# Expert tokens fetched and outputs stored by indirect row transfers in place of 0/1 products, and the next expert's first pieces ahead of the last down pieces

## The diff under test

The normalised tokens go to a DRAM tensor once (`tokens_dram`), issued by ScalarE. For each expert TensorE multiplies `sf` by a table `val` with two columns (`indices`), which yields for each of the 128 slots a token number and an output row; VectorE writes both as integers (`slots`). GpSimd fetches the 128 rows into `xg` with an indirect transfer; TensorE turns them in two groups of 4 transposes (`tokens_turned`), and they are split as before, into the other half of a doubled `xeh` and `xel`. The outputs of experts 0 to 6 go ungated to `ot` and by an indirect transfer to rows of `parts_dram`, one for each pair of token and choice; that tensor is zeroed in the dense part. During the last expert GpSimd reads it back into `yl`, and VectorE adds it, weighted, in three steps (`parts_added`). The last expert's output still goes the old way. The next expert's first `OPEN` = 4 pieces now stand ahead of the last two down pieces, and `hTh` and `hTl` are doubled. In the opening half of the router's products go ahead of the last dense piece, the tokens are multiplied by the norm's gain before the root, and the matrix `rt` is cleared earlier. `sr`, `hth` and `htl` are gone.

```diff
+OPEN = 4
+TURN = [(0, p) for p in range(OPEN, NE - 2)] + [(1, p) for p in range(OPEN)] + [(0, NE - 2), (0, NE - 1)]
+LAST_TURN = [(0, p) for p in range(OPEN, NE)]
+PAIRS = 2 * T
...
+    xeh = at("xeh", [P, KT, 2 * CAP], F32R, b_off + 16896)
+    xel = at("xel", [P, KT, 2 * CAP], F32R, b_off + 25344)
+    xg = at("xg", [CAP, D], F32, c_off)
+    hTh = at("hTh", [P, 2, EC], F32R, c_off + 4096)
+    hTl = at("hTl", [P, 2, EC], F32R, c_off + 8192)
...
+    ot = at("ot", [CAP, D], F32, c_off + 12288)
...
+    slots = at("slots", [CAP, 2, 4], I32, stat_off + 2080)
+    tokens_dram = nc.dram_tensor("tokens_normed", (T, D), F32).ap()
+    parts_dram = nc.dram_tensor("expert_parts", (PAIRS + CAP, D), F32).ap()
...
+        def load(ps, e, i, de, p):
+            sp.wait_ge(lo_done, place_no(ps, e, i) - RAW + 1)
+            slot = (OPEN + i) % RAW
+            dst = raw[:, slot, :].rearrange("p (t n) -> p t n", n=EC)
+            sp.dma_start(dst, moe_source(e + de, p)).then_inc(landed[slot], 16)
 
...
+            for p in range(OPEN):
+                load(ps, 0, p - OPEN, 0, p)
+            with sp.Fori(0, EXPERTS - 1) as e:
+                for i, (de, p) in enumerate(TURN):
+                    load(ps, e, i, de, p)
+            for i, (de, p) in enumerate(LAST_TURN):
+                load(ps, EXPERTS - 1, i, de, p)
...
+        own(pool.memset(zeros[:, :, :], 0.0))
+        own.settle()
+        for t in range(2):
+            pool.dma_start(parts_rows(parts_dram)[:, t, :, :], zeros[:, :, :]).then_inc(zeroed, 16)
...
+        def gather(ps, e):
+            pool.wait_ge(idx_done, 8 * ps + e + 1)
+            if 8 * ps + e > 0:
+                pool.wait_ge(xt_ready, 2 * (8 * ps + e))
+            pool.indirect_dma_start(xg[:, :], None, tokens_dram,
+                                    bass.IndirectOffsetOnAxis(slots[:, e % 2, 0:1], 0)).then_inc(xg_in, 16)
+
+        def scatter(ps, e):
+            pool.wait_ge(ot_done, 2 + 2 * (7 * ps + e + 1))
+            pool.indirect_dma_start(parts_dram, bass.IndirectOffsetOnAxis(slots[:, e % 2, 1:2], 0), ot[:, :],
+                                    None).then_inc(scattered, 16)
+            pool.wait_ge(scattered, 16 * (7 * ps + e + 1))
+            pool.sem_inc(ot_free, 1)
+
+        def parts(ps):
+
+            for t in range(2):
+                pool.dma_start(yl[:, t, :, :], parts_rows(parts_dram)[:, t, :, :]).then_inc(yl_in, 16)
+            pool.dma_start(yl[0:TS, 2, :, :], parts_dram[2 * TP:PAIRS, :].rearrange("(p k) d -> p k d", k=2)).then_inc(yl_in, 16)
...
+            gather(ps, 0)
+            for e in range(EXPERTS - 1):
+                gather(ps, e + 1)
+                scatter(ps, e)
+            parts(ps)
...
+        pool.sem_inc(ot_free, 1)
+        pool.wait_ge(hn_stored, 48)
+        run_pass(0)
...
         product("o1", 3, x_hi, x_lo, (x_done, XW["att1"]))
-        residual_turned(0)
+        residual_turned("ya", 0)
+        pe.wait_ge(wr_scaled, 1)
+        route = aux("route")
+        logits(route, 0, 4)
         product("o1", 1, x_hi, x_lo, start=3)
...
+        logits(route, 4, KT).then_inc(aux_ready, 1)
+        residual_turned("yb", 1)
...
-        def gather(ready):
-
-            pe.wait_ge(s_built, ready)
-            for dst, k0 in ((XB, 0), (G[1], 4)):
-                for kk in range(4):
-                    for tt, n_rows in TT:
-                        for part in (hth, htl):
-                            mm = pe.matmul(dst[:, kk * CAP:(kk + 1) * CAP], part[0:n_rows, tt, (k0 + kk) * P:(k0 + kk + 1) * P],
-                                           sr[0:n_rows, tt, :], start=(tt == 0 and kk == 0 and part is hth),
-                                           stop=(tt == 2 and part is htl), skip_group_check=True)
-                mm.then_inc(gat_ready, 1)
...
+        def indices(ps, e, first=False):
+
+            pe.wait_ge(sf_built, 8 * ps + e + 1)
+            if not first:
+                pe.wait_ge(xel_done, 2 * (8 * ps + e))
+            for tt, n_rows in TT:
+                mm = pe.matmul(XB[:, 0:2], sf[0:n_rows, tt, :],
+                               val[0:n_rows, tt, :, :].rearrange("p e v -> p (e v)")[:, bass.ds(2 * e, 2)],
+                               start=(tt == 0), stop=(tt == 2), skip_group_check=True)
+            mm.then_inc(idx_ready, 1)
+
+        def tokens_turned(ps, e, half):
+
+            if half == 0:
+                pe.wait_ge(idx_done, 8 * ps + e + 1)
+                pe.wait_ge(xg_in, 16 * (8 * ps + e + 1))
+            else:
+                pe.wait_ge(xel_done, 2 * (8 * ps + e) + 1)
+            for k in range(4):
+                mm = turn(XB[:, k * P:(k + 1) * P], xg[:, (4 * half + k) * P:(4 * half + k + 1) * P], P)
+            mm.then_inc(xt_ready, 1)
...
-            if kind == "u" and half == 0 and c >= 1:
-                transposes(ps, e, c - 1)
-            if kind == "u" and half == 1 and c == 0:
-                pe.wait_ge(y_added, sums(ps, e, 0))
-                prepare(e)
-            if p == NE - 2:
-                transposes(ps, e, CH - 1)
-                if not last:
-                    pe.wait_ge(prep_done, 8 * ps + e + 1)
-                    gather(8 * ps + e + 2)
-            pe.wait_ge(lo_done, piece_no(ps, e, p) + 1)
...
+            if kind == "u" and half == 1 and de == 0 and not opens:
+                if last and c == 1:
+                    prepare(ps)
+                if not last and c == 2:
+                    indices(ps, e + 1)
+                if not last and c in (4, 5):
+                    tokens_turned(ps, e + 1, c - 4)
...
+        def expert(ps, e, slot):
+
+            for i, (de, p) in enumerate(TURN):
+                piece(ps, e, i, de, p, slot)
...
+        act.wait_ge(inv_done, 1)
+        act.wait_ge(hg_done, 6)
+        for tt, n_rows in enumerate(ROWS):
+            act.activation(hnf[0:n_rows, tt, :], hnf[0:n_rows, tt, :], ACT.Copy,
+                           scale=small[0:n_rows, 5 + tt:6 + tt]).then_inc(hn_done, 1)
         for tt, n_rows in enumerate(ROWS):
             act.wait_ge(hn_done, tt + 1)
-            act.activation(hth[0:n_rows, tt, :], hnf[0:n_rows, tt, :], ACT.Copy).then_inc(hth_done, 1)
+            act.dma_start(tokens_dram[tt * P:tt * P + n_rows, :], hnf[0:n_rows, tt, :]).then_inc(hn_stored, 16)
...
+            if kind == "g" and half == 0 and de == 0 and not opens and not last and c in (5, 6):
+                tokens_hi(ps, e + 1, c - 5, 1 - slot)
+            if not last or i + SPLIT < len(LAST_TURN):
+                split_moe(ps, e, i + SPLIT)
+
+        def expert(ps, e, slot):
+            for i, (de, p) in enumerate(TURN):
+                piece(ps, e, i, de, p, slot)
+            act.wait_ge(ot_free, 7 * ps + e + 1)
+            act.wait_ge(piece_done, place_no(ps, e, NE))
+            for half in range(2):
+                act.activation(ot[:, half * 512:(half + 1) * 512], ACC[half][:, :], ACT.Copy).then_inc(ot_done, 1)
+
+        def last_expert(ps):
+            e = EXPERTS - 1
...
+
+        def gained(name, half):
+
+            for tt, n_rows in enumerate(ROWS):
+                cols = slice(half * 512, (half + 1) * 512)
+                dve.wait_ge(*job_out(name, tt))
+                dve.tensor_tensor(hnf[0:n_rows, tt, cols], ytok[0:n_rows, tt, cols], frow[0:n_rows, cols], ALU.mult)\
+                    .then_inc(hg_done, 1)
+
+        dve.wait_ge(ld_frow, 16)
+        gained("ya", 0)
...
-        dve.wait_ge(tok_sum, 6)
-        dve.tensor_tensor(small[:, 45:48], small[:, 16:19], small[:, 19:22], ALU.add).then_inc(tok_sum, 1)
-        inv_tok = small[:, 5:8]
-        dve.wait_ge(tok_root, 1)
-        own(dve.reciprocal(inv_tok, small[:, 2:5]))
-        own.settle()
-        dve.wait_ge(ld_frow, 16)
-        for tt, n_rows in enumerate(ROWS):
-            dve.scalar_tensor_tensor(out=hnf[0:n_rows, tt, :], in0=ytok[0:n_rows, tt, :], scalar=small[0:n_rows, 5 + tt:6 + tt],
-                                     in1=frow[0:n_rows, :], op0=ALU.mult, op1=ALU.mult).then_inc(hn_done, 1)
...
-        for tt, n_rows in enumerate(ROWS):
-            dve.wait_ge(hth_done, tt + 1)
-            own(dve.tensor_tensor(htl[0:n_rows, tt, :], hnf[0:n_rows, tt, :], hth[0:n_rows, tt, :].bitcast(F32), ALU.subtract))
...
+        gained("yb", 1)
+        dve.wait_ge(tok_sum, 6)
+        dve.tensor_tensor(small[:, 45:48], small[:, 16:19], small[:, 19:22], ALU.add).then_inc(tok_sum, 1)
...
+        def slots_out(ps, e, slot, first=False):
+
+            dve.wait_ge(idx_ready, 8 * ps + e + 1)
+            if not first:
+                dve.wait_ge(ot_free, 7 * ps + e)
+            dve.tensor_copy(slots[:, slot, 0:1], XB[:, 0:1])
+            dve.tensor_scalar(slots[:, slot, 1:2], XB[:, 1:2], tok[:, 3:4], None, ALU.add).then_inc(idx_done, 1)
...
+        def parts_added(ps, tt):
+
+            dve.wait_ge(yl_in, 48 * (ps + 1))
+            n_rows = ROWS[tt]
+            for k in range(2):
+                if tt + k > 0:
```

(55 more changed lines are left out.)

424 lines of the change are left out of this document (225 added, 199 removed).

## The computation

```python
def moe_swiglu(h, w_router, w_gate, w_up, w_down):
    logits = (h @ w_router).astype(jnp.float32)
    top_v, top_i = lax.top_k(logits, TOP_K)               # 2 of 8
    top_w = jax.nn.softmax(top_v, axis=-1)
    gates = jnp.sum(jax.nn.one_hot(top_i, N_EXPERTS) * top_w[..., None], axis=-2)
    for e in range(N_EXPERTS):
        out = out + gates[..., e:e+1] * swiglu(h, w_gate[e], w_up[e], w_down[e])
```

## Baseline

| | |
|---|---|
| median of 3 runs | 1947.66 us (1945.69 to 1947.73) |
| the profiled execution | 1948.49 us |
| its span | 1946.8 us |
| mean granted TensorE clock | 0.945 |
| first expert product to the end | 855.9 to 1946.8 us |
| moved between HBM and SBUF | 492.16 MB in 282,730 packets |

### Its profile

How to read it: one execution, slowest core, us unless ns; L and a number is a source line. 1 busy time by engine, 2 the same in 40 slices (tenths; PEclk the granted TensorE clock), 3 DMA queues, 4 the chain that set the end, 5 groups by cost and what they waited for, 6 DMA issues and landing times.

```text
span 1946.8 us, 26228 instructions
## 1 busy us (share of the span) xinstructions
PE 1843.6 (95%) x10006; PEld 1561.7 (80%) x10006; DVE 1435.6 (74%) x1691; ACT 1080.3 (55%) x1043; POOL 35.7 (2%) x58
## 2 busy tenths in 40 slices
PE   5998989999999899879999999999999999999996
PEld 4988559999988794668888888888888888888884
DVE  5566756664689667449878788788688788786886
ACT  3543344443455543437757667567577576575673
POOL 0000100000000101000000000000000000000000
PEclk8999799999999896969989999899899999998998
DMA  8744735656632367319979979799799799798992
GB/s 253 231 156 166 268 121 154 188 168 192 206 119 99 102 225 257 133 61 365 375 242 371 356 275 371 279 334 371 264 338 376 257 369 372 255 366 297 321 371 88
DMA packets 282730, 492.16 MB, mean 253 GB/s; under 512 B 7712, under 2 KB 99872, under 8 KB 282634
## 3 DMA queue, kind: packets, MB, share of 16 engines
q1 hardware_dynamic: 271946, 449.59, 66.4%
q0 software_dynamic: 10704, 41.48, 5.8%
HBM read 485.57 MB, written 6.41 MB: 253 GB/s over the span
## 4 chain that ended last, share of the span: by engine, by line
PE 88%; DVE 5%; DMA 3%; ACT 2%; issue 2%; SPq 0%; DVEq 0%; ACTq 0%
PE bank L906 16%; PE bank L908 15%; PE bank L907 15%; PE bank L563 8%; PE bank L564 8%; PE bank L565 8%; PE bank L840 4%; PE bank L587 2%; PE bank L628 2%; PE bank L579 2%; DVE kv L1502 1%; DMA kv<-in_cache_mem_k 1%; PE bank L739 1%; DMA raw<-in_w_xk 1%; PE bank L731 1%
## 5 line engine op out<-in xcount | busy, mean ns | idle before, releaser
L1747 DVE TENSOR_TENSOR wlo<-raw,whi 128x2048 fp32r<-128x2048 f32 x333 | 761.7, 2288 | 151.6 <-ACT whi L1216 151.2
L1216 ACT ACTIVATE whi<-raw 128x2048 fp32r<-128x2048 f32 x333 | 638.2, 1917 | 259.7 <-PE bank L908 259.7
L906 PE MATMUL bank<-whi,xeh 128*128 128x512 f32 x896 | 357.8, 399 | 1.5 <-DVE xel L1761 1.5
L908 PE MATMUL bank<-whi,xel 128*128 128x512 f32 x896 | 352.7, 394 | 0.0
L907 PE MATMUL bank<-wlo,xeh 128*128 128x512 f32 x896 | 350.0, 391 | 0.0
L563 PE MATMUL bank<-xh,whi 128*128 128x264 f32 (+1 forms) x1056 | 305.5, 289 | 19.0 <-DVE xl L1360 8.0
L1289 DVE TENSOR_TENSOR wlo<-raw,whi 128x2048 fp32r<-128x2048 f32 (+1 forms) x93 | 210.8, 2267 | 147.2 <-ACT whi L960 146.9
L564 PE MATMUL bank<-xl,whi 128*128 128x264 f32 (+1 forms) x1056 | 301.6, 286 | 0.0
L565 PE MATMUL bank<-xh,wlo 128*128 128x264 f32 (+1 forms) x1056 | 301.5, 285 | 0.0
L960 ACT ACTIVATE whi<-raw 128x2048 fp32r<-128x2048 f32 (+1 forms) x93 | 175.6, 1890 | 171.2 <-PE bank L565 157.4
L563 PEld LDWEIGHTS bank<-xh,whi 128*128 128x128 f32 x1056 | 201.5, 191 | 20.8 <-issue 16.3
(11 more groups left out here) (298 smaller groups left out, 2120.5 us busy)
## 6 DMA issues: line engine op xcount, KB each, us to landing
raw<-in_moe_w_gate SPq DMA_DIRECT2D x112, 1024.0 KB, 5.3
raw<-in_moe_w_up SPq DMA_DIRECT2D x112, 1024.0 KB, 5.3
raw<-in_moe_w_down SPq DMA_DIRECT2D x112, 1024.0 KB, 5.3
kv<-in_cache_mem_k POOLq DMA_DIRECT2D x16, 1024.0 KB, 6.7
raw<-in_b_w_pw SPq DMA_DIRECT2D x12, 1024.0 KB, 5.7
raw<-in_ffn_w_gate SPq DMA_DIRECT2D x11, 1024.0 KB, 5.3
raw<-in_ffn_w_up SPq DMA_DIRECT2D x11, 1024.0 KB, 5.3
raw<-in_w_xk SPq DMA_DIRECT2D x8, 1024.0 KB, 10.4
```

The lines of the kernel that those rows point to most:

```text
L906: pe.matmul(y[:, :], x_hi, w_hi, start=first, stop=False)
L908: mm = pe.matmul(y[:, :], x_lo, w_hi, start=False, stop=last)
L1216: act.activation(whi[:, p % SPLIT, :], raw[:, p % RAW, :], ACT.Copy).then_inc(hi_done, 1)
L1747: dve.tensor_tensor(wlo[:, p % SPLIT, :], raw[:, p % RAW, :], whi[:, p % SPLIT, :].bitcast(F32), ALU.subtract).then_inc(lo_done, 1)
```

## Measured

Faster: a run takes 4.9% less time than it did.

| | before | changed |
|---|---|---|
| median | 1946.7 us | 1852.1 us (1846.0 to 1852.6) |
| span of the profiled execution | 1946.8 us | 1850.7 us |
| mean granted TensorE clock | 0.945 | 0.963 |
| first expert product | 855.9 us | 849.9 us |
| moved | 492.16 MB | 505.99 MB |

The ratio is 0.951, with a 95% interval of 0.9486 to 0.9533. The change gains 95 us; 106 were forecast, so the kernel came out 11 us above the point and inside the range of 1828 to 1868. 1852 is also exactly what the DMA rival had said. The trace has to tell whether that is the reason.

What follows compares the result with a forecast made beforehand. The prediction took TensorE's products to bound the expert part, with 16.4 us of each expert not pieces. Terms of -102.7, -3.4 and -0.2 sum to -106.3, giving 1841 us against the median; range 1828 to 1868.

Steps and rivals of the forecast that it cites:

- the DMA rival: Expert part: if 371 GB/s is all there is, an expert takes 121.5 us and the kernel 1852; chance 0.15.
- Experts 0 to 6, -102.7: First seven experts: fetching, storing, preparing and half clock go, transposes and index products come; 120.2 us each, 14.7 less.
- TensorE without a gap from chunk 6 of one expert to chunk 0 of the next: Sign of being right, at the passage between experts, with about 120.2 us between fetches.
- I am wrong: Stated failure test: an expert takes over 122 us, or the opening comes after 856.
- I take nothing for the bodies: Experts' added ScalarE and VectorE work costs nothing; at full length 5.1 us an expert, 36 in all.
- The starving rival: Expert part: ScalarE and VectorE additions delay TensorE by 5.1 us an expert in full, 1877 us; chance 0.08.
- Fetches and stores hidden: Experts' indirect transfers cost nothing: rows are asked for 25.4 us after their numbers; the store waits for nothing near.
- Opening, -3.4: Before the first expert: tokens stored and fetched before turning, first product at 852.5; bounds -5.2 to +3.6 us.
- Last expert, -0.2: Last expert: -3.5 us from moving the turn ahead of a down piece, +3.3 from adding the parts.
- The wait of 1.90 us: Last expert's turn: this wait goes, with 1.6 us of half-clock products behind it, -3.5 us together.
- The additions: Last expert: VectorE's `parts_added` costs +1.1 us in each of three chunks, +3.3; bounds 0 to 7.5.

Runs made afterwards that it cites:

- e1: The changed kernel with TensorE's loop of two experts written out for experts 0 to 5; 1843.0 us, 0.9478 of before.
- e12: The changed kernel without the low-token by high-weight products in up and down pieces, 862 products a body in place of 1086; no time given, jump stalls 4.49 and 4.54 us.
- e6: On e1's kernel, VectorE writes the next expert's row numbers at chunk 4 in place of chunk 3; 1870.6 us, 0.9592 of before.
- e11: On e8's kernel, all 48 router products behind the last dense piece in place of half ahead of it; 1835.0 us, 0.941 of before.
- e8: On e1's kernel, last expert's six additions at six places and the last turn's splits ahead of a piece's split; 1833.8 us, 0.9409, again 1838.1.
- e4: On e1's kernel, GpSimd also copies 1 MB of weights to a scratch tensor in each of seven experts; 1841.1 us, 0.9466 of before.
- e7: On e1's kernel, GpSimd also copies 4 MB of weights to a scratch tensor in each of seven experts; 1884.8 us, 0.9666 of before.
- e2: The kernel before with TensorE's loop of one expert made three rounds of two and one expert behind; 1968.8 us, 1.0119 of before.

## Looking back

### Why the prediction was right, and by how much it was off

The gain of some 100 us and its main mechanism came as forecast, but there is luck in 1852 lying inside the range. The bounds of the forecast itself end at 1845; the room above stood there for the DMA bound and for starving, and neither happened. What filled it, the jumps, was in no term and no rival.

**Experts 0 to 6, -102.7: right, and incomplete.** The sum of what goes and comes, 120.2 us an expert, is in the trace as 120.23. The signal "TensorE without a gap from chunk 6 of one expert to chunk 0 of the next" failed at two of seven places, and the two experts there took 126.45 and 124.39 us, over the 122 that was to mean "I am wrong". The step that failed is one the prediction did not take: the cost of an expert was read from its pieces, not from the loop that holds them. The loop of two stood in the diff. Its price is 4.2 to 6.2 us at each of two jumps, 8.5 to 10.4 in all; e1 took it away and got it back. The Trainium skill, "Runtime: NRT & Kernel Launch", section Instruction fetch mechanics, has a rule of this kind: an engine's instructions pass through a small buffer that is filled in order, in blocks of 256, and a taken branch to a target outside the current window of two blocks waits for a fetch. The fetches at the jumps of the long bodies agree, with 35 packets on q8. The window does not: a round of the kernel before is far longer than two blocks and comes back with no packet and no gap. The same section puts TensorE's buffer at 2048 instructions. In its trace a round of e12 has some 866 products, as many weight loads and some 170 others, about 1900 in all, and they did not stay. The measurement decides: by this case one should not count on more than the 1290 or so instructions of a round of the kernel before (in its trace 601 products, their loads and 87 more). What e12 expected had counted 1830 and 1250.

**"I take nothing for the bodies": right.** TensorE waits for `wlo` nowhere in the seven bodies but behind a jump. The starving rival is out.

**Fetches and stores hidden: right.** Fetches land in 4.2 to 7.1 us, stores in 8.3 to 9.1; the cover was 20.7, not 25.4, because a place in VectorE's program is not a time on TensorE (e6). In e6, with 3.9 us from the issue to TensorE's asking, they were not hidden.

**Opening, -3.4: right in sign, measured -6.1, or -6.3 from the mark** (38.26 us from there to the first expert product, against 44.53). Three terms were mis-sized by 2 us and more. The last dense piece ends 4.2 us later, not 2.1: I had priced the router's products and not the half clock behind them (e11). VectorE's routing adds some 2.6, not 4.8; the two cancel, and the copies end at 837.7, for 837.6 forecast. The store was taken as `out_v`'s 6.0 us and took 2.6, from 837.74 to 840.37, below the 4.2 that I had as its lower bound: two of its three parts were already on their way, and the last is 8 rows. The fetch took 4.4 (4.2 forecast), turning and splitting 5.2 (4.6). By the estimate from the Trainium skill, "DMA: Bandwidth & Descriptors", anatomy of one DMA, store and fetch take 7.6 us; they took 7.0, so that page was nearer than my row. It states its figure for transfers that GpSimd issues, though, and the store is ScalarE's, in three parts.

**Last expert, -0.2: about +2, with both terms wrong.** The wait of 1.90 us and the half clock behind it stayed, since the turn moved by a piece but the splits of `hTh` and `hTl` kept standing behind those of a piece, so their chain grew as long as the cover. The additions cost 0.42, 0.42 and 0.40 us, 1.2 in all for 3.3. e8 took both away. The rest of the +2, about 1 us, I have not traced.

**The rivals.** The DMA bound forecast the very time that was measured, for the wrong reason: e1 went below it with the same bytes, e4 added 1 MB an expert for nothing, e7 found the bound at 391 GB/s. A matching total is no proof of a mechanism. Steps together: -6.1 - 102.7 + 10.4 = -98.4, and the spans differ by 96.1; the 2.3 between them is what is left for the last expert.

### What to carry to other kernels

When a change makes a hardware loop's body longer, price the jump back: see whether the instruction queue is silent inside the loop before, and if it is, keep the body that short or write the loop out; here writing it out costs 16 KB packets that hide, and the jumps don't. Count cover between engines from the start of the writing instruction to the start of the asking one in the trace, not in places of a program. A few narrow products ahead of wide ones can cost clock on top of their own time, here 1.6 us on 2.66.

The best of these kernels, e8's, does 1834 to 1838 us, 0.941 to 0.943 of the kernel before, against 0.949 to 0.951 for the change as it was made.

### What the runs showed of the hardware

- A jump back over 1086 products stalls TensorE by 2.2 to 3.2 us at once, and in one of the two profiles by another 1.2 us some products on; over the body of e2 by 2.8 and 3.25 us, over 862 products, with DMA at its bound, by 4.5 us at once. Over 598 products it costs nothing, with no instruction packets for 790 us.
- With one core at work DMA took 384 GB/s without a change in the kernel's time, and stopped at 391 with copies beside the loads (e7) and at 386 without (e12).
- An indirect fetch of 128 rows of 4 KB takes GpSimd 0.96 us to issue and lands in 6.1 to 7.1 us beside 375 GB/s of loads, in 4.2 us in the opening, without them; an indirect store takes 1.92 us to issue and lands in 8.3 to 9.1 us.
- Three writes of 1.08 MB together, issued as their sources were ready, had landed 2.6 us after the last source.
